# First stage of a hybrid decoder layer: order of the weight and x requests, and who does the norm steps

### What is the reference?

```python
mod = jax.nn.silu(c) @ w_ada[l] + b_ada[l]
sh1, sc1, gt1, sh2, sc2, gt2 = [m[:, None, :] for m in jnp.split(mod, N_MOD, axis=-1)]
h = rmsnorm(x, g_pre_mix[l]) * (1.0 + sc1) + sh1       # x: (8, 2048, 1024)
z = h @ w_in[l]
fq, fk, fv, ff, mq, mk, mv, mi, mf, mo = jnp.split(z, cuts, axis=-1)
...
# forgetting attention over fq, fk, fv, ff; mLSTM over mq, mk, mv, mi, mf, mo
# output projection, residual, second norm, ConvFFN, residual
```

### What was edited?

Four things change in the first stage. The V weights and the constants are requested right behind the k and q weights, without waiting for the second x block. The second x block is requested when 8 of the 16 modulation columns are done, not all 16; the third waits in addition until the V weights have landed. The square of a block is done in two halves, each with its own signal. Of the scale-and-shift steps, tiles 1, 3, 5 and 7 of the first block and all eight of the second are done on ScalarE; the others stay on VectorE.

```diff
-                    SQ = AP(BIGA, 16384, 3 * 512, [[2048, 8], [1, 512]])
...
+                H_DVE, H_ACT = [4, 4, 12, 20], [4, 12, 12, 12]
...
                     for n, ch in enumerate((4, 0, 5, 1, 6, 2, 7, 3)):
                         pool.dma_start(out=W[ch], in_=d_wfm[ch * 128:(ch + 1) * 128, :]).then_inc(s_w[ch], 16)
-                    pool.wait_ge(s_xb[1], 16)
                     pool.dma_start(out=WTV, in_=d_wtv).then_inc(s_wtv, 16)
                     pool.dma_start(out=cb[:], in_=d_consts).then_inc(s_cb, 16)
                     pool.wait_ge(s_modps, 16)
-                    pool.wait_ge(s_h, 8)
+                    pool.wait_ge(s_h, H_DVE[0])
...
                     for blk in range(4):
                         if blk == 1:
-                            sp.wait_ge(s_modps, 16)
+                            sp.wait_ge(s_modps, 8)
+                        if blk == 2:
+                            sp.wait_ge(s_wtv, 16)
                         if blk >= 2:
-                            sp.wait_ge(s_h, 8 * (blk - 1))
+                            sp.wait_ge(s_h, H_DVE[blk - 2])
+                            sp.wait_ge(s_ha, H_ACT[blk - 2])
...
                 def pe_ssum(blk):
-                    pe.wait_ge(s_sq, blk + 1)
                     for kc in range(8):
+                        if kc % 4 == 0:
+                            pe.wait_ge(s_sq, 2 * blk + 1 + kc // 4)
...
                             if s == 0:
-                                pe.wait_ge(s_h, 8 * blk + kc + 1)
+                                if blk == 0:
+                                    pe.wait_ge(s_ha if kc % 2 else s_h, kc // 2 + 1)
+                                elif blk == 1:
+                                    pe.wait_ge(s_ha, 4 + kc + 1)
+                                else:
+                                    pe.wait_ge(s_h, H_DVE[blk - 1] + kc + 1)
...
-                    act.activation(SQ, XB[blk % 2].rearrange("p (c l) -> p c l", l=512), AF.Square).then_inc(s_sq, 1)
+                    for hf in range(2):
+                        act.activation(AP(BIGA, 16384, 3 * 512 + hf * 8192, [[2048, 4], [1, 512]]),
+                                       XB[blk % 2][:, hf * 2048:(hf + 1) * 2048].rearrange("p (c l) -> p c l", l=512),
+                                       AF.Square).then_inc(s_sq, 1)
+
+                def act_h(blk, c):
+                    act.wait_ge(s_xn, blk * 8 + c + 1)
+                    act.activation(hblk(c, blk), XB[blk % 2][:, c * 512:(c + 1) * 512], AF.Identity,
+                                   bias=modT[:, c:c + 1], scale=der[:, c:c + 1]).then_inc(s_ha, 1)
...
                     act_rstd(0)
+                    act.wait_ge(s_der, 1)
+                    act.wait_ge(s_mod, 16)
+                    for c in (1, 3, 5, 7):
+                        act_h(0, c)
...
                         if blk == 0:
                             act_rstd(1)
-                        for tt in range(blk * 4, blk * 4 + 4):
...
+                            for c in range(4):
+                                act_h(1, c)
+                            act_v(0)
+                            for c in range(4, 8):
+                                act_h(1, c)
+                            act_v(1)
+                            act_v(2)
+                            act_v(3)
+                        else:
+                            for tt in range(blk * 4, blk * 4 + 4):
+                                act_v(tt)
...
-                    for c in range(8):
+                    for c in (0, 2, 4, 6):
                         dve_h(0, c)
...
-                            for u in range(9):
-                                dve_norm(1, u)
+                            for c in range(8):
+                                dve_xn(1, c)
```

More of the change, by code:

```diff
@@ L186, in build_nc @@
                 s_h = sem("dve_hA")
+                s_ha = sem("act_hA")
+                H_DVE, H_ACT = [4, 4, 12, 20], [4, 12, 12, 12]
                 s_wtv = sem("dma_wtv")
@@ L377, in pe_f @@
                         if blk == 3:
-                            pe.wait_ge(s_h, 8 * (blk + 1))
+                            pe.wait_ge(s_h, H_DVE[blk])
                             pe_gates(3)
@@ L465, in act_square, with act_v @@
                         act.wait_ge(s_ssum, blk)
-                    act.activation(SQ, XB[blk % 2].rearrange("p (c l) -> p c l", l=512), AF.Square).then_inc(s_sq, 1)
+                    for hf in range(2):
[6 more added lines that the diff above has]
+                                   bias=modT[:, c:c + 1], scale=der[:, c:c + 1]).then_inc(s_ha, 1)
+                def act_v(tt):
+                    act.wait_ge(s_vps, tt + 1)
+                    if tt == 0:
+                        act.wait_ge(s_ones, 1)
+                    act.activation(AP(VA, NVA, tt * 528, [[66, 8], [1, 64]]),
+                                   AP(PSALL, 4096, (tt % 4) * 512, [[64, 8], [1, 64]]), AF.Copy).then_inc(s_va, 1)
                 def act_rstd(blk):
```

### What did one profiled run look like?

The page is one execution under the profiler, slowest core; times in us unless marked ns, Lnnn a source line. Parts: engine busy times, 40 slices in busy tenths (PEclk is TensorE's granted clock), DMA queues, the critical chain, the costliest instruction groups (busy, mean ns, idle before and its releaser), DMA issues.

```text
span 1034.2 us, 17590 instructions; the slowest of 8 cores (1028.1 to 1034.2 us)
## 1 busy us (share of the span) xinstructions
PE 918.8 (89%) x6070; PEld 469.6 (45%) x6070; DVE 567.4 (55%) x758; ACT 525.5 (51%) x849; POOL 296.8 (29%) x283
## 2 busy tenths in 40 slices
PE   1569999998989768965995999999999999999997
PEld 0224447776744343443443444444444444444443
DVE  6445541211128586866787577777777777122222
ACT  1134439999955564554797454545444544211111
POOL 5000002210004652472365244444444332100000
PEclk9969999999989898988998999999999999999999
DMA  9976009882005101043685255444322221242331
GB/s 185 184 173 133 1 10 141 114 126 41 3 21 128 26 2 26 16 63 80 210 236 188 41 82 82 71 67 77 61 37 35 42 42 46 78 139 90 116 123 61
DMA packets 36164, 87.85 MB, mean 85 GB/s; under 512 B 3696, under 2 KB 3984, under 8 KB 35824
## 3 DMA queue, kind: packets, MB, share of 16 engines
q0 software_dynamic: 21456, 41.59, 26.5%
q1 hardware_dynamic: 14624, 45.15, 13.4%
HBM read 111.12 MB, written 16.79 MB: 124 GB/s over the span
## 4 chain that ended last, share of the span: by engine, by line
PE 73%; DMA 7%; ACT 6%; DVE 6%; issue 5%; POOL 2%; DVEq 0%; ACTq 0%; POOLq 0%; SPq 0%
PE ps L1356 30%; PE ps L1432 15%; PE ps L440 6%; PE ps L849 6%; DMA sb_wa<-wada 4%; PE ps L347 3%; PE ps L355 3%; PE ps L457 3%; PE ps L861 3%; DMA sb_OT<-xT 2%; DVE sb_Ym L1141 1%; ACT sb_jkC L1270 1%; PE ps L1259 1%; ACT sb_jkC L1278 1%; DMA sb_FW<-wtv 1%
## 5 line engine op out<-in xcount | busy, mean ns | idle before, releaser
L1356 PE MATMUL ps<-sb_BIGA,sb_AR 128*128 128x512 bf16 x1408 | 305.7, 380 | 0.0
L1389 DVE SCALAR_TENSOR_TENSOR sb_AR<-ps,sb_smalls,sb_AR 128x1024 f32<-128x1024 f32 (+2 forms) x176 | 225.8, 1283 | 87.7 <-ACT sb_AR L1365 78.5
L1356 PEld LDWEIGHTS ps<-sb_BIGA,sb_AR 128*128 128x128 bf16 x1408 | 138.2, 98 | 167.2 <-issue 2.2
L1365 ACT ACTIVATE sb_AR<-ps,sb_smalls 128x1024 f32<-128x1024 f32 x88 | 106.0, 1204 | 158.8 <-PE ps L1356 158.8
L1432 PE MATMUL ps<-sb_wd,sb_G 128*128 128x512 bf16 x704 | 152.1, 379 | 0.0
L521 ACT ACTIVATE sb_ptf<-ps 128x512 bf16<-128x512 f32 (+1 forms) x288 | 135.6, 788 | 4.2 <-PE ps L440 2.9
L1343 POOL TENSOR_TENSOR sb_G<-sb_AR 128x2048 bf16<-128x2048 f32 x22 | 99.7, 4531 | 71.1 <-DVE sb_AR L1389 71.1
L1432 PEld LDWEIGHTS ps<-sb_wd,sb_G 128*128 128x128 bf16 x704 | 68.9, 98 | 83.1
L440 PE MATMUL ps<-sb_AR,sb_KZ 128*128 128x512 bf16 (+1 forms) x320 | 105.0, 348 | 1.2 <-ACT sb_VA L517 0.9
L457 PE MATMUL ps<-sb_VA,sb_ptf 128*128 128x65 bf16 x1088 | 80.0, 193 | 3.1 <-issue 2.6
L1468 DVE SCALAR_TENSOR_TENSOR sb_BIGA<-ps,sb_ssE,sb_BCE 128x1024 f32<-128x1024 f32 x16 | 20.5, 1284 | 109.8 <-ACT sb_ssE L1461 109.8
(11 more groups left out here) (176 smaller groups left out, 1108.7 us busy)
## 6 DMA issues: line engine op xcount, KB each, us to landing
sb_AR<-wup POOLq DMA_DIRECT2D x44, 256.0 KB, 3.8
sb_wa<-wada POOLq DMA_DIRECT2D x36, 256.0 KB, 5.0
sb_OT<-xT SPq DMA_DIRECT2D x4, 2048.0 KB, 18.5
sb_xtC<-x SPq DMA_DIRECT2D x16, 512.0 KB, 5.9
x1s<-sb_x1C SPq DMA_DIRECT2D x16, 512.0 KB, 6.8
sb_BIGA<-x1s SPq DMA_DIRECT2D x16, 512.0 KB, 4.3
out<-sb_BIGA SPq DMA_DIRECT2D x16, 512.0 KB, 2.9
sb_FW<-wfm POOLq DMA_DIRECT2D x24, 256.0 KB, 5.8
```

Source lines behind the costliest of these rows:

```text
L1356: ii = pe.matmul(PS[4 * (w % 2) + blk], W[w % 4][:, kc * 128:(kc + 1) * 128], hblk(kc, blk), start=(kc == 0), stop=(kc == 7))
L1365: act.activation(ACC[w % 3][:, hf * 1024:(hf + 1) * 1024], PSALL[:, o + hf * 1024: o + (hf + 1) * 1024], AF.Identity, bias=smalls[:, C_FCB ...
L1389: dve.scalar_tensor_tensor(ACC[w % 3][:, lo:hi], PSALL[:, o + lo - sh: o + hi - sh], smalls[:, C_FCW + ch * 3 + tap: C_FCW + ch * 3 + tap ...
```

### How fast was the old version?

| what | value |
|---|---|
| median of 3 runs | 1034.22 us (1033.68 to 1035.98) |
| profiled execution | 1035.78 us |
| its span on the slowest core (core 4) | 1034.2 us |
| spans of the eight cores | 1028.1 to 1034.2 us |
| PE busy | 918.8 us (89%) |
| DVE busy | 567.4 us (55%) |
| ACT busy | 525.5 us (51%) |
| POOL busy | 296.8 us (29%) |

### What was predicted before the run?

The prediction took transfers to set the pace in the first 83 us. Its stage times put the second block's projections at 76.5 instead of 82.4 us; that 5.9 us gain carries through to 1028.5 us, range 1025.0 to 1032.8.

### Did it help?

New time over old: 0.9928, so faster.

The changed kernel took 1026.35 us in the median against 1034.88 us before. The ratio is 0.9928, 95% interval 0.9909 to 0.9946: faster by 5.6 to 9.4 us, in the middle 7.5 us; the two medians are 8.5 us apart, inside this interval. (Runs in which one die was disturbed are left out of the ratio; the others lay between 1026.10 and 1027.71 us.)

The account below looks back on a forecast made before the run.

Parts of the forecast that it names:

- the loss of the modulation: First stage: modulation tiles lose about 7.5 us to the early second x block; first projection starts near 48.5 instead of 41.1.
- the time of the transfers: First stage, V weights' queue: 2 us start, 15 two x blocks, 41 for 24 tiles, 7.1 V weights, plus small constants.
- The V weights set the start of V, and V of the first block ran at the lower clock: First block before: V weights land at 71.6; V then takes 9.87 us at the lower clock against 6.91 for the next block.
- Projections of 17.1 us end near 65.7, sums near 67.4: First stage: projection takes 17.1 us as before, ending near 65.7; second block's column sums follow in 1.7 us, at 67.4.
- V weights land at 66 to 68, V starts at 67.7: First block: V weights land at about 66 to 68; V starts near 67.7 without a long pause, taking 6.9 us.
- Norm of the second block ends near 76, its projections start near 76.5: Second block: norm runs from near 69 to near 76 beside V; projections start at about 76.5 instead of 82.4.
- All that follows shifts with it: After the second block's projections start: everything later shifts with their gain of 5.9 us.
- The strongest way to the slow side: Projection and V: late weight tiles keep TensorE at lower clock; second block 4 us later, 1038 us; chance of slower 0.08.

### Why was the prediction right, and which of its terms were off?

The forecast was 1028.5 us, faster by 5.9 us, because the V weights would land earlier and TensorE would not wait for them. The kernel took 1026.35 us, and the mechanism is the one forecast: V weights on core 4 landed at 64.2 us instead of 71.6, V started at 64.3 instead of 71.7, and the idle time ahead of it fell from 5.6 to 1.3 us. Two terms of the forecast were too large, the loss of the modulation and the time of the transfers, and both pulled the same way, so the gain in the stage came out larger than forecast.

The main cause of the measured outcome is where the second and third x blocks stand in the order of transfers. With nothing but these two requests moved in the kernel before (second block at 8 modulation columns, third behind the V weights) it took 1026.47 us, ratio 0.9926, the same as the whole change. With the early V request in place neither is enough: the changed kernel with the second block late again took 1033.41 us (ratio 0.9978, interval reaching 1), with the third block let free 1033.71 us (0.9991, interval reaching 1). On the slowest core each undone alone gives back most of the gain; in the median core the attention still started 2.1 and 3.1 us earlier than before, of the 8.4 us of the whole change. No run moved just one of the two x requests in the kernel before, so what each is worth there stays open. Holding back the third block alone should bring some of it, by an estimate 3 us: from 59 to 72 us of the kernel before, while the V weights were coming, the x queue took 23.3% of the engines' time, 3.0 us.

Point by point:

- *The V weights set the start of V, and V of the first block ran at the lower clock.* Right, for the first part of V. Before, 32 matmuls took 9.87 us after a pause of 5.6 us; the granted clock was 0.50 (1.2 GHz) in their first 3.3 us and rose near 77.5 us (0.60 in the mean of 75 to 78 us); after, 7.07 us after a pause of 1.3 us, at 1.00 (2.4 GHz). At full clock the chain of waits has 6.91 us for 32, 216 ns for one. The Trainium skill, "TensorE: Matmul & The Clock Gate", section "Wait — 56ns, not 53.3ns?", gives 426.7 ns at 1.2 GHz and 215.7 ns at 2.4 GHz from start to start for 512 columns; this trace agrees with the second.
- *The modulation loses 7.5 us to the early x block.* This term was mis-sized: 3.9 us measured (the last modulation tile was used at 42.15 us against 38.28), and 4.0 us at the first projection (45.16 against 41.12), where 48.5 was forecast. I charged the whole x block to the modulation, as if it would be through before the last tile. In fact it landed at 50.3, 24.1 us after its request and 8 us after the last modulation tile. The queue shares of core 4 of the changed kernel from 28 us, when the bytes of this block begin, to 42 us size it (queue, packets, MB, share of 16 engines):

```profile
q0 software_dynamic: 904, 1.64, 69.6%
q1 hardware_dynamic: 680, 1.39, 34.3%
```

  34.3% of these 14 us are 4.8 us, which is near the loss of 3.9 us. Only 1.39 MB of the block's 2 MB went ahead of the last modulation tile, at about a third of the engines' time. The Trainium skill, "DMA: Bandwidth & Descriptors", section "Queues, rings and completion order", says that each DMA engine goes round the queue rows that have work, a packet at a time. The trace shows that neither queue starves the other, and that by time the split is far from even, 69.6% to 34.3%; it does not show single turns.
- *Projections of 17.1 us end near 65.7, sums near 67.4.* Off by the same start, and by 1 us of length: the projections took 16.1 us from 45.16 and the sums were done near 63.0.
- *V weights land at 66 to 68, V starts at 67.7.* Mis-sized in the same direction: they landed at 64.17. In the changed kernel the engines were busy almost without a gap up to then (share 0.59 only in the last 2 us), so the sum was the right kind of sum, but 2 us of start and 15 + 41 + 7.1 us are 65.1, 0.9 us too many, and the small constants added 1 to 3 us on top. The price of 152 GB/s for the software queue came from an average over 180 us; up to 64 us it wrote 7.50 MB in 72.6% of the time, constants included, which is 161 GB/s.
- *Norm of the second block ends near 76, its projections start near 76.5.* Both came earlier, with the sums and V: 71.7 and 72.03. The gain at that point was 10.2 us on core 4 and 9.1 us in the median core, instead of 5.9.
- *All that follows shifts with it.* Nearly right: of the 9.1 us, 8.4 us are left at the start of the attention and 8.1 us at the last matmul, median core. On core 4 TensorE now waits 0.8 us for the square of the third block, whose x was requested later.
- *The strongest way to the slow side (weight tiles dribbling in behind the x block, TensorE at the lower clock through projection and V).* It did not happen. TensorE's idle time ahead of the projections was 2.4 us against 2.3 us before, and the 64 matmuls took 16.1 us against 17.1. The lower clock held only for their first 4.5 us: the granted clock was 0.50 from 42 to 46 us, and 1.00 from 50 us on.

The forecast did not separate the parts of the change, and credited two that add little. Requesting the V weights early was in its reasoning as a cause; putting that wait back left V at 64.2 and the kernel at 1027.82 us (ratio 0.9937, interval 0.9913 to 0.9960). The norm steps on ScalarE are worth a stall of 1 us or less ahead of the second block: without them the attention started at 145.9 us instead of 144.9 in the median core where the V weights were requested early, and at 145.3 instead of 145.1 where they were not. In the total neither difference is clear of the intervals (0.9939 against 0.9928, and 0.9926 against 0.9937).

### What carries over to other kernels?

When a stage is bound by transfers, write down the order in which the bytes are needed and ask of each large transfer what it shares the engines with: here one 2 MB block was too late and the next, needed last, too early. In this kernel, being early in one queue did not protect the V weights from what another queue brought later (they landed at 69.9 us); holding the other back did (64.2 us), and requesting them only at 49.75 us, while their queue still had work ahead of them, lost nothing. Price a competing transfer by the part of it that falls before the deadline, at the share its queue gets, not by its whole size: here 4.8 us of 7.5.

### What did the runs show that was not expected?

- Two parts that each look like the gain are both needed beside the early V request: 1033.41 us with the second x block late and 1033.71 us with the third let free, 1026.35 us with both parts, 1034.88 us in the kernel before.
- The share of the x queue beside a full software queue was 34.3% (28 to 42 us, changed kernel) and 26.3% (40 to 62 us, second block late). A 2 MB block that needs 7.5 us of the engines by its own rate took 24.1 and 26.1 us to land.
- A request of the V weights 35 us later (49.75 against 14.57) did not make them land later (63.9 against 64.17, the slowest core of each kernel), although the forecast had named the early request as a cause.
